# Raw cache tiles, state stores, a small table and the norms' high copies moved in a one-core hybrid decoder step

**Profile.** One profiled execution on the slowest core, in us unless ns is written; L12 is line 12 of the kernel. 1 busy time (PEld: TensorE's weight loads), 2 busy tenths in 40 slices (PEclk: granted clock), 3 DMA queues, 4 the chain that ended last, 5 costly groups with the idle time before them and its releaser, 6 DMA issues. The chain is left out here.

```text
span 1506.9 us, 24969 instructions
## 1 busy us (share of the span) xinstructions
PE 1204.7 (80%) x8795; PEld 888.4 (59%) x8795; DVE 602.2 (40%) x1713; ACT 380.6 (25%) x855; POOL 233.2 (15%) x363
## 2 busy tenths in 40 slices
PE   5799994375799379998988957979786399999990
PEld 4799993242655267777767724968584144544540
DVE  3843355545376113434423434455247211211215
ACT  2100005420277114334433421003413011111112
POOL 2000000000300524424444000000000311111113
PEclk9899998566599679999999966989999599999995
DMA  6144433401550984779777353213352365555515
GB/s 180 29 86 95 119 98 133 143 1 45 202 217 1 206 216 127 197 193 222 210 195 192 103 181 72 70 42 130 110 210 103 139 267 221 208 202 232 211 42 184
DMA packets 180837, 219.80 MB, mean 146 GB/s; under 512 B 78200, under 2 KB 150888, under 8 KB 173640
## 3 DMA queue, kind: packets, MB, share of 16 engines
q1 hardware_dynamic: 151784, 154.51, 33.9%
q0 software_dynamic: 24832, 61.94, 13.1%
q10 hardware_dynamic: 4128, 2.10, 0.9%
HBM read 219.30 MB, written 41.60 MB: 173 GB/s over the span
## 5 line engine op out<-in xcount | busy, mean ns | idle before, releaser
L2762 PE MATMUL bank<-wgu,memtok 128*128 128x512 f32 x384 | 171.0, 599 | 1.8 <-DVE memtok L2965 1.8
L2762 PEld LDWEIGHTS bank<-wgu,memtok 128*128 128x128 f32 x384 | 73.6, 192 | 94.6 <-issue 94.6
L1628 POOL DMA_DIRECT2D rawc<-in_cache_nsa_kv x128 | 75.2, 588 | 172.8 <-PE bank L1811 153.2
L1686 DVE COPY ZTs<-bank 128x512 f32<-128x512 f32 x64 | 44.2, 690 | 120.3 <-PE bank L1740 120.3
L260 PE MATMUL bank<-h_high,w_low 128*128 128x272 f32 x384 | 82.5, 297 | 7.9 <-DVE w_low L220 4.0
L2784 PE MATMUL bank<-wdn,yT 128*128 128x512 f32 x192 | 86.5, 593 | 1.5 <-DVE yT L2970 0.9
L260 PE MATMUL bank<-h_high,w_high 128*128 128x272 f32 x384 | 81.3, 294 | 0.0
L260 PE MATMUL bank<-h_low,w_high 128*128 128x272 f32 x384 | 81.1, 294 | 0.0
L260 PE MATMUL bank<-n_high,w_low 128*128 128x272 f32 x256 | 56.8, 305 | 16.4 <-DVE n_low L370 9.8
L2970 DVE COPY yT<-bank 128x256 f32<-128x256 f32 x24 | 10.2, 424 | 148.3 <-PE bank L2772 148.3
L1751 PE MATMUL bank<-ZTs,xT 64*128 64x128 f32 x1024 | 67.5, 288 | 0.9 <-DVE ZTs L1686 0.9
(11 more groups left out here) (579 smaller groups left out, 2294.8 us busy)
## 6 DMA issues: line engine op xcount, KB each, us to landing
kv<-in_cache_nsa_kv SPq DMA_DIRECT2D x256, 128.0 KB, 3.2
wgu<-in_exp_w_gate SPq DMA_DIRECT2D x24, 1024.0 KB, 4.8
wgu<-in_exp_w_up SPq DMA_DIRECT2D x24, 1024.0 KB, 7.0
wdn<-in_exp_w_down SPq DMA_DIRECT2D x24, 1024.0 KB, 4.9
rawc<-in_cache_nsa_kv POOLq DMA_DIRECT2D x128, 128.0 KB, 3.7
ring<-in_cache_nsa_kv POOLq DMA_DIRECT2D x112, 128.0 KB, 3.0
rows_dram<-ring POOLq DMA_DIRECT2D x24, 512.0 KB, 18.5
ring<-in_w_in SPq DMA_DIRECT2D x44, 256.0 KB, 3.7
```

The source lines that it names most:

```text
L1628: return eng.dma_start(dst[64 * half:64 * half + 64, :, :, :].rearrange("p a c n -> p a (c n)"), cache[bass.ds(page, 1), :, :, kinds, :].r ...
L1686: copy(ZT[:, :, :, 8 * j:8 * j + 8], z_bank(j)[:, :].rearrange("p (u n c) -> p u c n", u=4, c=16)).then_inc(z_out[who], 1)
L2762: mm = pe.matmul(gemm_big[n % 2][:, :].rearrange("p (m f) -> p m f", m=2), XT[:, n % 2, k, :], w[:, :, k, :], start=(k == 0), stop=(k == K ...
```

**Timings so far.**

| | before |
|---|---|
| median of 3 executions | 1498.25 us (1496.61 to 1504.9) |
| the profiled execution, its own time | 1508.92 us |
| its span in the profile | 1506.9 us |
| mean granted TensorE clock | 0.872 |
| TensorE busy, matmuls | 1204.7 us, 80% |
| VectorE busy | 602.2 us, 40% |
| ScalarE busy | 380.6 us, 25% |
| GpSimd busy | 233.2 us, 15% |
| DMA | 219.80 MB, mean 146 GB/s |

**Task.**

```python
def trunk_layer(x, p, nsa_fn, ml_state, lru_state, mkv):
    h = rms_norm(x, p['norm_mix'])                       # norm 0 (norm 1: the memory's)
    pt = split_in(h @ p['w_in'])
    ya, C, n, m = mlstm_group(pt, p, ...)                # returns the states C, n, m
    yb, conv, h_last = rglru_group(pt, p, ...)           # h_t = a_t * h_(t-1) + u_t
    yc, kv_rows, win_rows = nsa_fn(pt)
    x = x + mix_out(ya, yb, yc, p, x.dtype)              # norm of each head, then w_out
    x = x + cross_attend(rms_norm(x, p['norm_xa']), mkv, p)       # norm 2
    x = x + hier_moe(rms_norm(x, p['norm_ffn']), p)               # norm 3

def nsa_sample(pt, p, slopes, kv_pool, l, page_table, win_buf):
    raw = kv_pool[l, page_table, :, 0:2].reshape(B, past, 2, G, D)    # pages of 128 rows
    ...
    kc = compress(raw[:, :, :, 0], p, 0)                 # gelu(blocks of 32 rows @ phi_w1) @ phi_w2
    vc = compress(raw[:, :, :, 1], p, 1)
    o_cmp, p_cmp = cmp_attend(q, kc, vc, qpos, slopes)
    ...
```

**Change tried.**

- The first 8 raw tiles of the first sequence are loaded into `ring` by SyncE's queue one stage earlier, at the start of the prompt attention (c6). GpSimd loads tiles 8 to 15 into `rawc` at the start of c7. The page of zeros that c6 writes to `rows_dram` gets its own buffer, so that `ring` is free.
- The stores of the mLSTM states C and n move from the end of the mLSTM stage to the start of the next one, behind the load of the page table and ahead of the load of the prompt table, which waits for all stores as before.
- The head table is loaded in two parts: all partitions of its first 128 columns, and 16 partitions of the rest.
- The copies of the norms' high parts go from VectorE to ScalarE.
- The recurrence of the sample tokens in RG-LRU handles both halves of the width in one instruction, its last copies are fewer, and three of them stand earlier.

```diff
+        def norm_high(act, k, out, parts, width=NT):
+
+            for t in range(KT):
+                act.wait_ge(norm_ready, KT * k + t + 1)
+                act.activation(parts[0][:, t, 0:width], out[:, t, 0:width], ACT.Copy).then_inc(x_high, 1)
...
                     dve.scalar_tensor_tensor(out=out[:, t, 0:width], in0=x[:, t, 0:width],
                                              scalar=vecT[:, gain + t:gain + t + 1], in1=stdt[:, 0:width],
                                              op0=ALU.mult, op1=ALU.mult).then_inc(norm_ready, 1)
-                if 1 <= t <= KT:
-                    dve.wait_ge(norm_ready, KT * k + t)
-                    dve.tensor_copy(parts[0][:, t - 1, 0:width], out[:, t - 1, 0:width]).then_inc(x_high, 1)
                 if t >= 2:
                     dve.wait_ge(x_high, before + t - 1)
...
                     norm_act(act, 0, xT, hT)
+                    norm_root(act, 0)
                     norm_act(act, 1, mT, hmT, NM)
+                    norm_high(act, 0, hT, hparts)
+                    norm_root(act, 1, NM)
+                    norm_high(act, 1, hmT, hmparts, NM)
...
-                    for k in range(2):
-                        def step(x, t):
-                            return x[:, k, TP:NT].rearrange("p (b t) -> p b t", t=ST)[:, :, t]
-                        for t in range(ST):
-                            prev = lruT[:, k, 24:32] if t == 0 else step(h, t - 1)
-                            c.step(dve.tensor_tensor(step(h, t), step(gr, t), prev, ALU.mult))
-                            c.step(dve.tensor_tensor(step(h, t), step(h, t), step(gi, t), ALU.add))
-                    c.step(dve.tensor_copy(hl[:, :, 0:1], h[:, :, TP - 1:TP]))
...
+                    def step(x, t):
+                        return x[:, :, TP:NT].rearrange("p k (b t) -> p k b t", t=ST)[:, :, :, t]
+                    for t in range(ST):
+                        prev = lruT[:, :, 24:32] if t == 0 else step(h, t - 1)
+                        c.step(dve.tensor_tensor(step(h, t), step(gr, t), prev, ALU.mult))
+                        c.step(dve.tensor_tensor(step(h, t), step(h, t), step(gi, t), ALU.add))
+                    dve.tensor_copy(hl[:, :, 0:1], h[:, :, TP - 1:TP])
+                    dve.tensor_copy(hl[:, :, 1:9], step(h, ST - 1)).then_inc(last_done, 1)
...
-                    sp.wait_ge(cp_out, 1)
-                    store(sp, O["C_p"][0, 0].rearrange("h e d -> e h d"), Cp[0:HD, :, :])
-                    store(sp, O["n_p"][0, 0:1], Cp[HD:HD + 1, :, :])
-                    for h in range(MLH):
-                        sp.wait_ge(cn_out, h + 1)
-                        store(sp, O["C_s"][0, :, h].rearrange("b e d -> e b d"), Cn[0:HD, h, :, :])
-                        store(sp, O["n_s"][0:1, :, h, :], Cn[HD:HD + 1, h, :, :])
...
+                    sp.dma_start(pages[:, :], I["page_table"].rearrange("b n -> (b n)").rearrange("(a n) -> a n", a=1))\
+                        .then_inc(pg_here, 16)
+                    store(sp, O["C_p"][0, 0].rearrange("h e d -> e h d"), Cp[0:HD, :, :])
+                    store(sp, O["n_p"][0, 0:1], Cp[HD:HD + 1, :, :])
+                    for h in range(MLH):
+                        store(sp, O["C_s"][0, :, h].rearrange("b e d -> e b d"), Cn[0:HD, h, :, :])
+                        store(sp, O["n_s"][0:1, :, h, :], Cn[HD:HD + 1, h, :, :])
                     sp.wait_ge(out_dma, stores[0])
                     sp.dma_start(tab[:, :, :], K["prompt"]).then_inc(tab_here, 16)
...
-            zrow = ring[:, 0, :, :].rearrange("p k n -> p (k n)")
+            zrow = t6("zrow", [P, D])
...
                     load_phi_rows(sp, x_flat[:, 0:32 * P].rearrange("p (t h) -> p t h", h=P), 0, w1k_here)
+                    sp.wait_ge(pg_here, 16)
+                    page = page_numbers(SP, 0, 0)
+                    for j in range(CT // 2):
+                        for part in range(2):
+                            page_half(sp, rawc2[:, j, :, :, :], page[2 * j + part], part, slice(0, 2))\
+                                .then_inc(raw0_here[j], 16)
...
-            def raw_slot(j):
+            def raw_slot(j, first=False):
+                j = (j + CT // 2) % CT if first else j
                 return rawc[:, j, :, :, :] if j < CT // 2 else rawc2[:, j - CT // 2, :, :, :]
...
-                    load_raw(sp, SP, lambda j: raw0_here[j - CT // 2], 0, late, None)
...
-                    load_raw(pool, POOL, lambda j: rawc_here[j], 0, early, None)
-                    load_raw(pool, POOL, lambda j: rawc_here[j], 1, early, 0)
+                    load_raw(pool, POOL, lambda j: rawc_here[j - CT // 2], 0, late, None)
+                    load_raw(pool, POOL, lambda j: rawc_here[j], 1, early, CT // 2)
                     load_raw(pool, POOL, lambda j: rawc_here[j], 1, late, 0)
...
-                    sp.dma_start(heads[:, :], K["heads"]).then_inc(heads_here, 16)
+                    sp.dma_start(heads[:, 0:KT * 16], K["heads"][:, 0:KT * 16]).then_inc(heads_here, 16)
+                    sp.dma_start(heads[0:16, KT * 16:], K["heads"][0:16, KT * 16:]).then_inc(spread_here, 16)
```

More of the change, by code:

```diff
@@ L314, in norm_act, with norm_root @@
                 act.activation(out[:, t, 0:width], x[:, t, 0:width], ACT.Square).then_inc(sq_ready, 1)
+        def norm_root(act, k, width=NT):
             act.wait_ge(ss_ready, k + 1)
@@ L798, in _ @@
                     dve.tensor_scalar(lam[:, 7, :], acc, -16.0, None, ALU.mult).then_inc(sp_done, 1)
+                    for k in range(2):
+                        dve.tensor_copy(cl[:, k, 3:27].rearrange("p (b j) -> p b j", b=NB), xsam[:, k, :, ST:ST + 3])
+                    dve.tensor_copy(cl[:, :, 0:3], xpad[:, :, TP:TP + 3])
                     dve.wait_ge(gates_done, 4)
@@ L807, in _ @@
                     for k in range(2):
-                        c.step(dve.tensor_tensor_scan(h[:, k, 0:TP], gr[:, k, 0:TP], gi[:, k, 0:TP], 0.0,
-                                                      ALU.mult, ALU.add))
-                    for k in range(2):
-                        def step(x, t):
-                            return x[:, k, TP:NT].rearrange("p (b t) -> p b t", t=ST)[:, :, t]
-                        for t in range(ST):
-                            prev = lruT[:, k, 24:32] if t == 0 else step(h, t - 1)
-                            c.step(dve.tensor_tensor(step(h, t), step(gr, t), prev, ALU.mult))
-                            c.step(dve.tensor_tensor(step(h, t), step(h, t), step(gi, t), ALU.add))
-                    c.step(dve.tensor_copy(hl[:, :, 0:1], h[:, :, TP - 1:TP]))
[L818 to L823, removed]
+                        ins = dve.tensor_tensor_scan(h[:, k, 0:TP], gr[:, k, 0:TP], gi[:, k, 0:TP], 0.0,
+                                                     ALU.mult, ALU.add)
+                    c.step(ins)
+                    def step(x, t):
[6 more added lines that the diff above has]
+                    dve.tensor_copy(hl[:, :, 1:9], step(h, ST - 1)).then_inc(last_done, 1)
                     dve.wait_ge(lru_act, 4)
@@ L1286, in _ @@
                 def _(sp):
+                    sp.dma_start(pages[:, :], I["page_table"].rearrange("b n -> (b n)").rearrange("(a n) -> a n", a=1))\
[5 more added lines that the diff above has]
+                        store(sp, O["n_s"][0:1, :, h, :], Cn[HD:HD + 1, h, :, :])
                     sp.wait_ge(out_dma, stores[0])
                     sp.dma_start(tab[:, :, :], K["prompt"]).then_inc(tab_here, 16)
-                    sp.dma_start(pages[:, :], I["page_table"].rearrange("b n -> (b n)").rearrange("(a n) -> a n", a=1))\
-                        .then_inc(pg_here, 16)
                 @block.gpsimd
@@ L1369, in _, with page_numbers, page_half @@
                                       .to_broadcast([P, REP, G, HD]), ALU.mult)
+        rawc2 = ring[:, :, :, :].rearrange("p u k n -> p (u k n)").rearrange("p (j a c n) -> p j a c n", a=2, c=2, n=P)
+        raw0_here = [sem(f"raw0_here{j}") for j in range(CT // 2)]
+        cache = I["cache_nsa_kv"][0].rearrange("n (p a) c g d -> n p a c (g d)", a=2)
+        def page_numbers(eng_type, b, j):
+            _, page = nc.values_load_multi_w_load_instructions(
+                pages[0:1, bass.ds(b * NPB + 2 * j, 16)], engines=[eng_type],
+                min_val=0,
+                max_val=I["cache_nsa_kv"].shape[1] - 1)
+            return page
+        def page_half(eng, dst, page, half, kinds):
+            return eng.dma_start(dst[64 * half:64 * half + 64, :, :, :].rearrange("p a c n -> p a (c n)"),
+                                cache[bass.ds(page, 1), :, :, kinds, :].rearrange(
+                                    "n p a c m -> p (n a) (c m)"))
+        SP, POOL = mybir.EngineType.SP, mybir.EngineType.Pool
         with ExitStack() as c6:
@@ L1584, in build @@
             Os = t7("Os", [P, P])
-            rawc2 = ring[:, :, :, :].rearrange("p u k n -> p (u k n)").rearrange("p (j a c n) -> p j a c n", a=2, c=2, n=P)
```

(21 more changed lines are left out.)

**After the run.** New time over old: 0.9751, so faster.

| | before | after |
|---|---|---|
| median of 4 executions on one chip | 1497.49 us | 1460.70 us |
| lowest to highest | 1496.61 to 1504.90 | 1460.43 to 1463.60 |
| the profiled execution: its time, its span | 1508.92, 1506.9 us | 1460.43, 1458.4 us |
| mean granted TensorE clock in it | 0.872 | 0.879 |
| VectorE busy, ScalarE busy | 602.2, 380.6 us | 590.1, 400.8 us |

The ratio is 0.9751 with an interval of 0.9729 to 0.9774: 36.8 us less by the medians, 36.2 by the fastest. VectorE is busy 12.1 us less, 10.2 of them in the three stretches with the norms, whose copies have gone, and 2.0 in RG-LRU; ScalarE is busy 20.2 us more.

What follows compares the result with a forecast made beforehand. Where the change acts, TensorE waits at seams or runs at VectorE's pace. Terms 15 + 6.5 + 4.7 + 2 + 2.8 + 2.7 + 2 = 35.7 us, 2 given back: 1464.5 us, between 1456 and 1475.

Steps and rivals of the forecast that it cites:

- the seams of the forecast: Places between stages or at VectorE's pace where TensorE waits; each taken by itself, their gains summed to 35.7 us.
- The 2 us given back: Paged attention: a microsecond or two of waits for the second sequence, taken off the summed gain of 35.7 us.
- The raw tiles: Start of the paged attention: eight tiles in the ring beforehand let the hidden product start near 519 instead of 534.35, 15 us.
- State stores: End of mLSTM: without the ten stores the barrier comes right behind VectorE's last result, 6.5 us; the next stage hides them.
- The norm before the router: A copy of 0.36 us with overlap leaves VectorE's chain for each of eight tiles: 2.8 us.
- The norm before the cross attention: A copy of 0.36 us with overlap leaves VectorE's chain for each of eight tiles: 2 us.
- the first two norms: Together 4.7 us, because TensorE stands up to 6.6 us for weights that VectorE splits only after both.
- the recurrence of the sample tokens: RG-LRU: small links cost 0.21 us each; thirteen fewer on the chain give 2.7 us.
- the smaller head table: Wait for the head table: about 2 us off its 5.4 us.
- The way it could have ended slower: Prompt attention's bias table held up, 20 us; ScalarE's copies stalling VectorE, norms and lost clock, 20: about 1505; slower 0.02.

**Why the prediction was right, and where a reason under it was not.**

**Main cause.** The time fell from 1497.5 to 1460.7 us because waits at the seams between stages went away. The largest single one stood at the start of the stage that attends over the paged cache. Its first product, the hidden product, needs all 16 raw tiles of the first sequence. Now eight of them are loaded one stage earlier and TensorE turns them while GpSimd's queue brings the other eight, so that the hidden product starts 27.4 us after the stage's first TensorE instruction instead of 42.9. Put on the old kernel alone, this part brought 14.4 us (1496.53 to 1482.15); taken out of the new one it cost 12.7 (1460.43 to 1473.15). Next come the ten state stores: put back alone they cost 7.3 us (1460.43 to 1467.74). With the norms' high copies (the copy that makes a tile's high part) back on VectorE the kernel took 5.4 to 6.8 us more. The remaining parts were read from the traces only: 2.7 us in RG-LRU, and up to 3.0 between the paged stage and the norm before the cross attention, where the head table lies.

**Adding up seams.** The forecast took each seam by itself, summed 35.7 us, gave 2 back and came to 1464.5. The fastest executions lie 36.2 us apart. That this is so near the sum is in part luck. Between the two traces the seams of the forecast gave 38.7 us (4.9, 2.7, 7.2, 15.5, 3.0, 2.7 and 2.7), 3.0 more than forecast, and the whole gained 2.5 less than that. The single runs show the same: the raw tiles were worth 12.7 to 14.4 us in the whole and 15.5 to 16.2 at their seam, the copies 5.4 to 6.8 in the whole and 9.5 at their three seams, where the forecast had 9.5 too; only the stores were worth as much in the whole (7.3) as at their seam (7.2). Where the difference goes wasn't settled. That the parts add up holds where it was tried: the raw tiles' part has nearly the same worth with and without the others. The 2 us given back were meant as waits for the second sequence. Something of them is there: the first two sequences took 85.1 us instead of 84.1, which is as much as the stretch ahead of them, from the hidden product to the first `importance` product (a small one that stands once in each sequence), had gained. The stages between the seams kept their length: the compressed prompt keys and prompt attention took 118.9 us before and 118.8 after, though 2 MB more were loaded there and the prompt table went out 8.7 us later.

**The raw tiles: size right, mechanism half right.** The old kernel took the eight tiles of GpSimd's queue (buffer `rawc`) first and those of SyncE's queue (buffer `ring`) behind them. The forecast read the 16.2 us from 518.11 to 534.35 as the second half's turn, which follows the first half's. Eight tiles that are there are turned in 7.3 us. The other 9 came from a competition between transfers that the forecast didn't see: as soon as a `rawc` tile was turned, GpSimd issued the second sequence's tile into its place, and those travelled beside the first sequence's last ring tiles. With only that held back, in the old kernel, the hidden product started 33.6 us after the stage's start instead of 42.9. With the halves swapped but both loaded at the stage's start it started after 39.3, so the swap gives 3.6 us by itself and the early load 11.9 more. The transfers' view of the old kernel from 518 to 534 us shows the two queues side by side (q0 is GpSimd's, q1 SyncE's, each with packets, MB, and the share of 16 engines' time; then issues of GpSimd, with their number, KB each, and the median us from issue to landing):

```profile
q0 software_dynamic: 893, 2.45, 64.4%
q1 hardware_dynamic: 1614, 1.56, 43.2%
...
ring<-in_cache_nsa_kv POOLq DMA_DIRECT2D x12, 128.0 KB, 7.4
rawc<-in_cache_nsa_kv POOLq DMA_DIRECT2D x6, 128.0 KB, 9.2
```

GpSimd's queue, with nothing but the second sequence's tiles, had more of the engines' time than the queue that TensorE was waiting for. The Trainium skill, in "DMA: Bandwidth & Descriptors", section "Issuing engines are not separate DMA queues", says that transfers run on the same 16 DMA engines and interleave whichever engine started them; this trace agrees, with both queues together at 107.6% of the 16 engines' time.

**What bounds that seam now.** TensorE is through with the eight early tiles 8.3 us after the stage's start, stands 6.2 us for GpSimd's first tile, and then takes one each 1.4 to 1.8 us as they land. That the end would be set by GpSimd's queue at its old times was in the forecast, and it was so: TensorE came to the last tile 25.4 us after the start, where in the old kernel it came to its last `rawc` tile at 25.8 and only then went on to the ring. The second sequence's tiles still go out 20.3 us after the start, as before. Now they stand in the same queue behind the last tiles of the first sequence, and TensorE waits for no other queue there:

```profile
496.72 9.88 POOL L1394 DMA_DIRECT2D rawc<-in_cache_nsa_kv  x16 [5.17 <-PE bank L1753]
```

**State stores.** The forecast had 6.5 us for moving the ten stores of the mLSTM states behind the barrier. In the old kernel the first store was issued in the moment VectorE had finished, and TensorE entered the next stage 8.4 us later; without them it enters 1.1 us behind VectorE's end, 7.3 us sooner. The term was 0.8 too small.

**Norms.** The forecast took a copy of 0.36 us out of VectorE's chain at each of a norm's eight tiles. The chain lost that, as read. The norm before the router gave 2.7 us against 2.8. The norm before the cross attention gave 2.7 against 2, since VectorE's chain set its end as it does in the other. For the first two norms the size came out (4.1 us by the run with the copies put back, 4.9 between the two traces, against 4.7) and the evidence was misread. The forecast had TensorE stand up to 6.6 us there for weights that VectorE splits only after both norms. That VectorE comes to them only then is so, but the wait of 6.6 us isn't there. It stands at the first weights behind the cross attention, at 1095.14 in the old trace, and it is still 6.6 us. The wait of the input product was 4.0 us, and fell to 2.2:

```profile
66.41 0.82 PE L260 MATMUL bank<-h_high,w_low 128*128 128x272 f32 x2 [3.97 <-DVE w_low L220]
```

```profile
62.52 0.52 PE L260 MATMUL bank<-h_high,w_low 128*128 128x272 f32 x2 [2.23 <-DVE w_low L220]
```

A row of the waits view sums all places of a line; its longest wait has to be looked up in the timeline before it is given to a seam. The product behind the wait starts 3.9 us sooner, 1.7 by the shorter wait and 2.2 because TensorE comes to the wait sooner. The clock fell behind both waits: after the 4.0 us the pairs took 0.66 us, at the lower level, until 72.0, and after the 2.2 us they took 0.41 at first and 0.66 from 64.0 to 66.7.

ScalarE had room, as forecast. Its copy of 128x544 takes 0.66 us against a tile's turn of 1.33 us on VectorE. The Trainium skill, in "VectorE: DVE Perf Modes", section "The TRN2 errata — SBUF-src ops pay a fixed extra latency per instruction", gives a ScalarE operation within SBUF as 224 cycles at 1.2 GHz plus the element count over a speed-up factor. With a factor of 1 that is an estimate of 0.64 us for 544 elements; the trace agrees with 0.66.

**Recurrence and head table.** The forecast had 2.7 us for thirteen links fewer in the recurrence of the sample tokens, and TensorE's wait for the end of that chain fell by 2.7 us, from 16.0 to 13.3. For the smaller head table it had 2. The wait for the table fell by 1.7 us, from 5.4 to 3.7, but the products behind it took 9.95 us instead of 9.37, so that the reciprocal of the head norms came only 1.3 us sooner. The other 1.7 us of that stretch stand behind it; no run ties them to the table. No run has either part alone.

**The way it could have ended slower.** The forecast named a late prompt table and ScalarE stalling VectorE, about 20 us each. Neither came about: the prompt attention kept its length, VectorE's turn per tile fell to 1.33 us, and no wait of TensorE for the table or for ScalarE's copies shows in the changed kernel.

**The 10.3 us that nobody forecast.** They stand in the paged stage behind the first sequence, and they aren't part of the gain: had the change brought them, the fastest executions would lie some 48 us apart, as the two profiled ones do, and not 36.2. The profiled execution of the old kernel was its longest, 1508.92 against a fastest of 1496.61, and most of the excess is this stretch. A sequence that takes about 42 us at a granted clock of 1.00 takes 47 at 0.93. The windows between the `importance` products of one sequence each (window, its length, TensorE busy and instructions, clock, DMA share, GB/s), in the old kernel:

```profile
732.86:780.09 47.23, 41.16 (x489) 0.93 0.80 204
```

the same sequence in the changed kernel:

```profile
702.10:744.31 42.21, 38.58 (x489) 1.00 0.76 198
```

and in the changed kernel with the stores put back, whose profiled execution took 1474.36 us where its fastest took 1467.74:

```profile
708.74:756.32 47.58, 41.47 (x489) 0.93 0.74 195
```

The long windows have a wait in common. In the old kernel's, TensorE stands 3.05 us for a tile of keys and values, and four turns take 1.12 us behind it, at the lower level, where four took 0.66 ahead of it:

```profile
755.65 0.66 PE L1795 MATMUL bank<-cst,kv 128*128 128x128 f32 x4
759.36 1.12 PE L1795 MATMUL bank<-cst,kv 128*128 128x128 f32 x4 [3.05 <-DMA kv<-in_cache_nsa_kv]
```

in the changed kernel the wait for that tile is 0.60 us and the clock stays:

```profile
726.15 0.66 PE L1809 MATMUL bank<-cst,kv 128*128 128x128 f32 x4 [0.60 <-DMA kv<-in_cache_nsa_kv]
```

Of the 5.0 us between the two windows, 2.4 are this wait and 2.6 are TensorE's longer busy time. All four windows of over 46 us in the traces (two in the old kernel, one in the changed kernel with the stores and one with the raw tiles as before) have a wait for keys and values of 3.0 to 3.3 us; no window at a clock of 1.00 has one over 1.9. Why that tile comes late in some executions was not settled.

**What to carry to other kernels.**

Look at seams one by one: how long TensorE waits behind the barrier and for whom; stores issued just ahead of a barrier hold it until they are issued (ten of them cost 7.3 us here), and a first load that doesn't depend on the stage can be issued in the one before. Before a wait for a transfer is put down to order or to latency, see what else the queues carry in that window: prefetch for the next round, let loose by buffers that come free, can slow down the load that is waited for now. Holding it back gained 9.3 us at the start of the stage and lost 6.8 in the first two sequences; loading half of the tiles a stage earlier kept its gain. A seam in a trace can promise more than the whole time gives: the copies' three seams added up to 9.5 us, and the whole moved by 5.4 to 6.8. When profiled spans differ by more than the times, look for the stretch that holds the excess, and in it for the wait behind which the granted clock fell, before explaining the rest.

**What the runs showed of the hardware.**

- GpSimd stood 5.33 us before its first issue, where the program reads 16 page numbers, and its 16 issues of 128 KB halves took 9.4 us; TensorE could turn the first tile loaded in this way 14.5 us after the stage began.
- Holding back the 16 transfers that another queue had issued meanwhile brought the hidden product forward by 9.3 us; the median time of a ring tile's half from issue to landing fell from 16.9 to 13.9 us.
- With the same instructions, a sequence of the paged stage took 42 us at a granted clock of 1.00 and 47 at 0.93. All windows of over 46 us had a wait of 3.0 to 3.3 us for one transfer; in the one that was read row by row the lower clock came behind that wait, and TensorE's busy time was 2.6 us longer.
